# Attention with scores made once and exponentials turned by TensorE, the second map scaled and added by Pool

## The edit

Each 128-query tile now has its scores made once, with queries on the partitions, over all 1280 keys in two and a half banks. VectorE takes the maximum of the tile, and ScalarE the exponential of it straight to SBUF, with the maximum as bias and the sum of the row as a second output. TensorE then transposes the exponentials, in 5 steps per unit of 256 queries (48 units); ScalarE and VectorE make the two parts from the transposed bank. The high and low parts of the values stand side by side as 128 columns, so that two products of parts are one matmul of 256 columns; the halves are summed when the result is turned back. In the differential heads Pool scales the second map by minus lambda times the ratio of the row sums and adds it to the first, ahead of the transposes. The eight row vectors are all made before the first head, on one partition, and are read back in later stages by broadcast loads. The loops over heads are written out.

```diff
@@ pool
+            def add_maps(n, a):
+
+                q = 2 * n + a
+                pool.wait_ge(a2["c_d"], q - 2 * DU + 1)
+                for i, cols in enumerate(PIECES):
+                    pool.tensor_scalar(E1[q % 2][:, cols], E1[q % 2][:, cols], CC[:, q % 8:q % 8 + 1], None, ALU.mult).then_inc(a2["sc_d"], 1)
+                    pool.wait_ge(a2["sc_d"], 2 * (q - 2 * DU) + i + 1)
+                    pool.tensor_tensor(EX[:, q % 4, cols], EX[:, q % 4, cols], E1[q % 2][:, cols], ALU.add).then_inc(a2["add_d"], 1)
...
@@ scalar
+            def exp_big(t):
+                dst, n, q, m = exp_target(t)
+                act.wait_ge(a2["es_d"], t + 1)
+                keys = slice(256, T) if t % 2 else slice(0, 1024)
+                banks = ps[:, 3:5, :] if t % 2 else ps[:, 0:2, :]
+                act.activation(dst[:, keys], banks.rearrange("p a b -> p (a b)"), ACT.Exp, bias=NB[:, t % 4:t % 4 + 1],
+                               accum_out=SM[:, q % 8, m, 1:2]).then_inc(a2["e_d"], 1)
...
+            def step_hi(n, j):
+
+                u = NSTEP * n + j
+                act.wait_ge(a2["pt_full"], slot_step[u] + 1)
+                if u >= 3:
+                    act.wait_ge(a2["pv_mm"], u - 2)
+                act.activation(pH[:, u % 3, :], ps[:, bank(slot_step[u]), :], ACT.Copy).then_inc(a2["ph_d"], 1)
...
@@ vector
+            def maximum(t):
+                dve.wait_ge(a2["s_mm"], t + 1)
+                flat = ps[:, 0:5, :].rearrange("p a b -> p (a b)")
+                dve.tensor_reduce(NB[:, t % 4:t % 4 + 1], flat[:, T:2 * T] if t % 2 else flat[:, 0:T], AX.X, ALU.max, negate=True).then_inc(a2["mx_d"], 1)
...
+            def step_lo(n, j):
+                u = NSTEP * n + j
+                dve.wait_ge(a2["ph_d"], u + 1)
+                dve.tensor_tensor(pL[:, u % 3, :], ps[:, bank(slot_step[u]), :], pH[:, u % 3, :].bitcast(F32), ALU.subtract).then_inc(a2["pt_free"], 1)
+
...
@@ tensor
-            def max_tile(kind, G, par, j):
...
-            def scores(kind, G, par, u, first=False):
...
+            def score(t, part):
...
+                    if head < GH:
+                        kv, sl = head // (GH // GKV), 2 * head % 4
+                        pe.matmul(ps[:, b, at], QB[:, sl, cols], KB[:, kv, keys], start=True, stop=False)
+                        mm = pe.matmul(ps[:, b, at], QB[0:64, sl + 1, cols], KB[0:64, kv, keys], start=False, stop=True)
+                    else:
+                        sl = (2 * (head - GH) + m) % 4
+                        mm = pe.matmul(ps[:, b, at], QB[0:96, sl, cols], KB[0:96, sl ^ 2, keys], start=True, stop=True)
...
+            def turn_weights(n, j):
+
+                u = NSTEP * n + j
+                slot = slot_step[u]
+                if n < DU:
+                    pe.wait_ge(a2["e_d"], tile(n, 1) + 1)
+                else:
+                    pe.wait_ge(a2["add_d"], 4 * (n - DU) + (4 if j else 3))
+                slot_wait(slot)
+                for b in range(2):
+                    for a in range(2):
+                        kt = 2 * j + b
+                        mm = pe.transpose(ps[:, bank(slot), b * 256 + a * P:b * 256 + (a + 1) * P], EX[:, (2 * n + a) % 4, kt * P:(kt + 1) * P], ident[:, :])
+                mm.then_inc(a2["pt_full"], 1)
...
+            def values(u):
...
+                pe.wait_ge(a2["pt_free"], slot_step[u] + 1)
+                for b in range(2):
+                    for part, x in enumerate((pH, pL)):
+                        mm = pe.matmul(ps[:, 7, 0:256], VB[:, v % 2, 2 * j + b, :], x[:, u % 3, b * 256:(b + 1) * 256],
+                                       start=(j == 0 and b == 0 and part == 0), stop=(j == NSTEP - 1 and b == 1 and part == 1))
+                mm.then_inc(a2["pv_mm"], 1)
...
+            for n in range(UNITS):
+                for j in range(NSTEP):
+                    for t, part in scores_at(n, j):
+                        score(t, part)
+                    for r in turns_at(n, j):
+                        turn(r)
+                    if j == 3 and n:
+                        turn_back(n - 1)
+                    turn_weights(n, j)
+                    u = NSTEP * n + j - 2
+                    if u >= 0:
+                        values(u)
```

More of the change, by code:

```diff
@@ L25 @@
 ST, CT = S // P, C // P
+NSTEP = 5
 TT = ST + CT
@@ L571, in build @@
+            "pv_mm", "ot_d", "subg_in", "sub_st")}
         NROW = 8
[L572 to L583, removed]
+        HEADS = GH + DH
+        UNITS = 4 * HEADS
@@ new lines, in build, with turns_at @@
+        first_turn = {}
+        for h in range(-1, HEADS):
+            mine = turns_during(h)
+            first_turn[h] = len(turns)
+            hosts += [(h, r * 13 // max(len(mine), 8)) for r in range(len(mine))]
+            turns += mine
+        first_turn[HEADS] = len(turns)
+        def turns_at(n, j):
+            return [r for r in range(first_turn[n // 4], first_turn[n // 4 + 1]) if hosts[r][1] == (n % 4) * NSTEP + j]
+        slot_turn, slot_step, slot_back = {}, {}, {}
+        count = 0
@@ new lines, in build @@
+        for r in range(first_turn[0]):
+            slot_turn[r] = count
+            count += 1
+        for n in range(UNITS + 1):
+            for j in range(NSTEP):
+                if n < UNITS:
+                    for r in turns_at(n, j):
+                        slot_turn[r] = count
+                        count += 1
+                if j == 3 and n:
+                    slot_back[n - 1] = count
+                    count += 1
+                if n < UNITS:
+                    slot_step[NSTEP * n + j] = count
+                    count += 1
@@ L606, in _, with ended_at, begun_before, load @@
+        def ended_at(n, j):
+            return [t for t, part in scores_at(n, j) if part]
+        def begun_before(n, j):
+            return ended_at(n, j - 1) if j else (ended_at(n - 1, NSTEP - 1) if n else [])
+        block = blk.enter_context(nc.Block())
         @block.sync
         def _(sp):
+            q_v = q_dram.rearrange("(t p) (h d) -> h p t d", p=P, d=GD)
+            k_v = k_dram.rearrange("(t p) (h d) -> h p t d", p=P, d=GD)
+            dq_v = dq_dram.rearrange("(t p) (h d) -> h p t d", p=P, d=GD)
+            def load(i):
+                is_k, kind, head = loads[i]
+                if i:
+                    sp.wait_ge(a2["rep_d"], max(r for r, x in enumerate(turns) if x.load == i - 1) + 1)
+                src = k_v[head if kind is gqa else GKV + head] if is_k else (q_v if kind is gqa else dq_v)[head]
+                sp.dma_start(raw[:, 0:(TT if is_k else ST), :], src).then_inc(a2["raw_in"], 16)
@@ L615, in _ @@
                 if i == 1:
[L617 to L641, removed]
+                    sp.dma_start(racc[:, :], A["adab_rows"]).then_inc(a2["adab_in"], 16)
+                    load(0)
+                if i == 3:
+                    load(1)
+            sp.wait_ge(a2["row_out"], NROW + 1)
+            sp.dma_start(rowv_dram, racc[:, :]).then_inc(a2["rowv_out"], 16)
+            for i in range(2, len(loads)):
+                load(i)
+            sp.wait_ge(a2["pt_free"], SLOTS)
             sp.dma_start(subg[:, :], A["subg"]).then_inc(a2["subg_in"], 16)
@@ new lines, in _ @@
+            for r in range(first_turn[0]):
+                repeat(r)
+            for i in range(2):
+                split_values(i, V[:, :, i, :])
+            for j in range(NSTEP):
+                for r in turns_at(0, j):
+                    repeat(r)
+            for n in range(UNITS):
+                if n + 1 >= DU and n + 1 < UNITS:
+                    add_maps(n + 1, 0)
+                if n + 1 < UNITS:
+                    for j in range(NSTEP):
+                        for r in turns_at(n + 1, j):
+                            repeat(r)
+                if n == 4 * (GH // 2) + 6:
+                    split_values(2, DVt[:, :, 0, :])
+                if n >= DU and n % 4 == 1 and n // 4 - GH < DH - 1:
+                    split_values(n // 4 - GH + 3, DVt[:, :, n // 4 - GH + 1, :])
+                if n + 1 >= DU and n + 1 < UNITS:
+                    add_maps(n + 1, 1)
@@ L761, in _, with turn_hi @@
-            for r in range(NR):
-                hi(gqa, 0, 0, r)
-            for kind, G0, after in ((gqa, 0, dif), (dif, GH, None)):
-                for par in range(2):
-                    soft(kind, G0 + par, kind, G0 + par + 1, par, first=(G0 + par == 0))
-                with act.Fori(1, 3) as it:
-                    for par in range(2):
-                        soft(kind, it * 2 + (G0 + par), kind, it * 2 + (G0 + par + 1), par)
-                soft(kind, G0 + 6, kind, G0 + 7, 0)
-                soft(kind, G0 + 7, after, G0 + 8, 1)
+            def turn_hi(r):
+                x, slot = turns[r], slot_turn[r]
+                act.wait_ge(a2["pt_full"], slot + 1)
+                dst = (KB if x.is_k else QB)[0:x.kind.rows, x.slot, x.t0 * P:(x.t0 + x.nt) * P]
```

(171 more changed lines are left out.)

445 lines of the change are left out of this document (149 added, 296 removed).

## What the kernel has to compute

```python
GQA_HEADS, GQA_KV_HEADS, GQA_HEAD_DIM = 8, 2, 64
DIFF_HEADS, DIFF_QK_DIM, DIFF_V_DIM = 4, 32, 64

# grouped-query
s = jnp.einsum('bkgqd,bksd->bkgqs', qblk, k).astype(jnp.float32) * scale
p = jax.nn.softmax(s, axis=-1).astype(v.dtype)
o = jnp.einsum('bkgqs,bksd->bkgqd', p, v)

# differential: two maps per head, one value product
s = jnp.einsum('bhmqd,bhmsd->bhmqs', qblk, k).astype(jnp.float32) * scale
p = jax.nn.softmax(s, axis=-1)
w = (p[:, :, 0] - lam * p[:, :, 1]).astype(v.dtype)
o = jnp.einsum('bhqs,bhsd->bhqd', w, v)
```

## The kernel as it stood

| what | value |
|---|---|
| median of 3 runs | 1724.11 us (1721.46 to 1727.52) |
| the profiled execution | 1723.16 us |
| its span | 1721.2 us |
| TensorE busy, granted clock | 1454.7 us (85%), 0.92 of full speed |
| VectorE busy | 1099.8 us (64%) |
| ScalarE busy | 786.3 us (46%) |
| Pool busy | 395.1 us (23%) |

### One profiled run, no edit

How to read it: one execution, slowest core, us unless ns; L and a number is a source line. 1 busy time by engine, 2 the same in 40 slices (tenths; PEclk the granted TensorE clock), 3 DMA queues, 4 the chain that set the end, 5 groups by cost and what they waited for, 6 DMA issues and landing times. The chain is left out here.

```text
span 1721.2 us, 22166 instructions
## 1 busy us (share of the span) xinstructions
PE 1454.7 (85%) x6260; PEld 999.3 (58%) x6260; DVE 1099.8 (64%) x1691; ACT 786.3 (46%) x1187; POOL 395.1 (23%) x336
## 2 busy tenths in 40 slices
PE   7798799388999999999998984997269999999950
PEld 1676578124555555565555543785258888888840
DVE  0748862246666666689889954553655256879926
ACT  0446541203555555577777770111144145758812
POOL 0320310102233222233333220332001111111114
PEclk9999899579999999999999996987579999999985
DMA  7310210863000000001000002221265476989934
GB/s 313 121 61 26 75 53 26 310 213 85 14 10 5 14 14 14 14 15 28 14 15 14 1 1 94 98 94 66 95 273 175 120 249 224 353 312 390 364 80 195
DMA packets 86223, 199.55 MB, mean 116 GB/s; under 512 B 43648, under 2 KB 46720, under 8 KB 74000
## 3 DMA queue, kind: packets, MB, share of 16 engines
q1 hardware_dynamic: 78560, 170.92, 27.1%
q0 software_dynamic: 6512, 23.66, 5.8%
q10 hardware_dynamic: 1088, 4.19, 0.6%
HBM read 167.89 MB, written 30.87 MB: 115 GB/s over the span
## 5 line engine op out<-in xcount | busy, mean ns | idle before, releaser
L759 ACT ACTIVATE pH<-pT 128x512 fp32r<-128x512 f32 x320 | 201.4, 629 | 164.8 <-PE ps L1018 159.4
L827 DVE TENSOR_REDUCE MX<-ps 128x1 f32<-128x512 f32 (+1 forms) x384 | 213.3, 595 | 70.0 <-PE ps L975 68.4
L753 ACT ACTIVATE pT<-ps 128x512 f32<-128x512 f32 x320 | 188.1, 588 | 82.3 <-PE ps L1002 41.9
L604 DVE TENSOR_TENSOR pL<-pT,pH 128x512 fp32r<-128x512 f32 x240 | 169.3, 706 | 55.4 <-ACT pH L759 53.7
L604 POOL TENSOR_TENSOR pL<-pT,pH 128x512 fp32r<-128x512 f32 x80 | 106.1, 1326 | 307.9 <-ACT pH L759 307.9
L1018 PE MATMUL ps<-pL,Vh 128*65 128x512 f32 x320 | 133.3, 417 | 22.8 <-DVE pL L604 16.5
L972 PE MATMUL ps<-K,Q 128*128 128x512 f32 (+3 forms) x384 | 149.4, 428 | 2.9
L1462 DVE TENSOR_TENSOR wlo<-wraw,whi 128x1024 fp32r<-128x1024 f32 x112 | 133.5, 1224 | 23.4 <-ACT whi L1562 17.5
L1696 PE MATMUL ps<-whi,xTh 128*128 128x512 f32 x352 | 141.0, 401 | 4.7 <-DVE xTl L1626 4.7
L1696 PE MATMUL ps<-wlo,xTh 128*128 128x512 f32 x352 | 138.8, 394 | 0.0
L1696 PE MATMUL ps<-whi,xTl 128*128 128x512 f32 x352 | 138.5, 394 | 0.0
(11 more groups left out here) (284 smaller groups left out, 2877.4 us busy)
## 6 DMA issues: line engine op xcount, KB each, us to landing
wraw<-in_wexp SPq DMA_DIRECT2D x84, 1024.0 KB, 9.8
ring<-in_ada_w SPq DMA_DIRECT2D x16, 1024.0 KB, 6.4
wraw<-in_w_in SPq DMA_DIRECT2D x32, 256.0 KB, 3.9
adar<-in_ada_w SPq DMA_DIRECT2D x2, 3072.0 KB, 17.9
xraw<-in_xT SPq DMA_DIRECT2D x4, 1280.0 KB, 20.9
kr<-k_dram SPq DMA_DIRECT2D x16, 320.0 KB, 3.9
wring<-in_w_out ACTq DMA_DIRECT2D x4, 1024.0 KB, 7.5
xt<-in_x SPq DMA_DIRECT2D x8, 512.0 KB, 3.9
```

Source lines behind the costliest of these rows:

```text
L604: eng.tensor_tensor(pL[:, u % 2, :], pT[:, u % 2, :], pH[:, u % 2, :].bitcast(F32), ALU.subtract).then_inc(a2[name], 1)
L753: act.activation(pT[:, u % 2, :], ps[:, u % 2, :], ACT.Exp, scale=kind.scale).then_inc(a2["exp_d"], 1)
L759: act.activation(pH[:, u % 2, :], pT[:, u % 2, :], ACT.Copy).then_inc(a2["phi_d"], 1)
L827: dve.tensor_reduce(MX3[:, j, b:b + 1], ps[:, 4 + b, 0:n], AX.X, ALU.max, negate=True).then_inc(a2["max_red"], 1)
```

## Measured

Run time went up by 6.1%.

The changed kernel takes 1828.81 us (median; 1824.12 to 1832.24), the kernel before 1723.11 us in the same comparison: a ratio of 1.061 (95% interval 1.058 to 1.064), slower by 106 us. The profiled execution took 1828.78 us, its span is 1827.0 us.

What follows compares the result with a forecast made beforehand. TensorE paces attention, with four nearly equal engine loads in differential units: 349 us grouped-query plus 248 us differential, 597 for 635 us, 38 us less, some 4 us given away; predicted 1690 us, range 1635 to 1755.

Steps and rivals of the forecast that it cites:

- unit of 256 queries in the differential part: Differential attention: four engines of nearly the same load, each waiting in order, give 15.5 us; 16 units 248 us.
- The grouped-query unit: Grouped-query attention: TensorE 9.5 us plus 1.4 us of waits between engines, 10.9 us; 32 units 349 us, against 364 us.
- The term that was mis-sized: Differential attention: Pool scales 1280 columns at the rate of its copy, 1.27 us each.
- The step that was missing: Differential unit: loads of VectorE about 13 us and Pool about 11 us, four engines nearly equal, taken to give 15.5 us.
- forecast gain of 23 us in this part: Differential attention: 16 units forecast at 248 us, against 271 us before the change.
- One price in that sum: Grouped-query unit on TensorE: eight 512-column score matmuls at 0.24 us each, within a sum of 9.5 us.
- The attention of the kernel before: Attention before the change: eight maps each of about 45.5 us and 33.9 us, 635 us in all.
- 38 us of forecast gain: Whole attention stage: 597 us for 635 us, of which some 4 us is given away again.
- The way to the other side: Attention: Pool's slow scaling in the loop gives 19 us per differential unit, 1763 us in all; slower had chance 0.28.
- the ring: Differential attention: loop of maximum, exponential, ratio, scale, add, transpose; with slow scaling in it, 19 us per unit.
- the main sum: Grouped-query unit: scores, values, 20 transposes and turns on TensorE 9.5 us, plus 1.4 us of waits, 10.9 us.
- The opening: Start of the kernel: longer, and with the row vectors read back it gives away some 4 us of the gain.

## Review

### Why the prediction was wrong

The prediction said 1690 us (range 1635 to 1755); the kernel took 1828.8 us. The largest error is the unit of 256 queries in the differential part, forecast at 15.5 us and measured at 23.0 us. The grouped-query unit and the kernel before were misread too, by less.

**The main cause.** In the differential heads, Pool's scaling and adding of the second map stand in a ring: add, transposes, high parts, exponential, scores, maximum, ratio, scale, add. The unit takes 23.0 us by the trace. With both of Pool's passes left out it took 16.8 us: they cost 6.1 us per unit, 98 us over the 16 units, of the 106 us by which the kernel got slower. The stretch of all value products says the same: 619.9 us before the change, 737.1 us after it, and 634.3 us with Pool's passes left out. With the scaling alone left out the unit took 17.3 us, so Pool's add alone nearly fits.

**The term that was mis-sized.** The prediction priced the scaling of 1280 columns at the rate of Pool's copy, 1.27 us. It took 3.76 us (0.92 for 256 columns and 2.84 for 1024), and with the add (put at 3.3 us, measured 3.08 us) Pool's two passes come to 13.7 us per unit instead of 9.2. Between the two widths the scaling goes at (2843 - 921) / 768 = 2.50 ns per column and the two-input add at 2.13 ns. The Trainium skill, GPSIMD Engine Reference, section 4.1, says that one-input operations on this engine are "roughly line-rate"; the copy goes at 0.99 ns per column, this one-input scaling by a per-partition factor at 2.50 ns, slower than the two-input add, and the measurement decides. For two inputs the Trainium skill, GPSIMD Engine Reference, section 3.1, has about 2.6 cycles per element at 1.2 GHz, an estimate of 2.17 ns, and the trace agrees with its 2.13 ns.

**The step that was missing.** The prediction took the four engines as loads side by side, the largest some 13 us, plus a little for waits: 15.5 us. Pool was idle for 7.0 us of a unit, waiting for a ratio: in the unit looked at, the exponential that the ratio needs had ended 3 us earlier, but the ratio stood on VectorE behind a maximum, and that behind a score tile. With only the ratio moved ahead of the maximum the unit took 20.1 us and the kernel 1781.6 us, 47 us less. The price of the scaling alone does not explain the miss: with no scaling at all the unit was still 17.3 us. And without either of Pool's passes it was 16.8 us with VectorE busy 174 of 252 us. By the timeline each of its four score tiles goes around TensorE, VectorE and ScalarE in some 4 us; no run tested that. Sixteen such units are 269 us, where the part before took 263: of the forecast gain of 23 us in this part nothing was there to be had in this order of work.

**The grouped-query units and the kernel before.** The prediction put a grouped-query unit at 10.9 us; it took 11.7 us in the steady part and 12.0 us over all 32, which stretch over 381 us where eight maps took 356. TensorE was busy 267 of 300 us there, 10.4 us per unit where the prediction summed 9.5, and idle 1.3 us (1.4 forecast). One price in that sum was taken from another form: a 512-column product of scores at 0.24 us. In the kernel before, the products for the maxima, of the form the new scores have, already started 0.43 us apart, and so did the new ones; the 256-column products of the values, put at 0.2 us, started 0.12 us apart and gave most of that back. Why the rest is missing was not tested. The attention of the kernel before was put at 635 us from two windows and took 619.9 us, so 15 of the 38 us of forecast gain were never there.

**The way to the other side.** The prediction's own way to a slower kernel named the ring and Pool's slow scaling, but with 19 us for the unit and 1763 us for the kernel; the measured unit was 4 us longer still. It counted the slow scaling as 6.6 us more per pair of tiles, though 2.5 us of that were in the forecast already, so 4.1 us more; the scaling took 7.5 us per pair, 5.0 us more. It gave the wait for the ratio, 7 us, no term of its own. Its 11.5 us for a grouped-query unit was nearer than the 10.9 us of the main sum. The range ended at 1755 us, below even this way.

**Not the clock.** TensorE's granted clock in the differential part fell from 0.99 to 0.64, and a slow TensorE is the easy reading. Ten matmuls per unit added ahead of the wait raised it to 0.79, and the unit went from 23.0 to 22.5 us only (1818.3 us). The added matmuls take time too, so what the low clock costs by itself is an estimate: the transposes and the score tile behind Pool's add were some 1.1 us longer than at full clock, 18 us over the 16 units. TensorE waited for Pool's add, 3.35 us at one place of the unit, and the four transposes behind that wait took 1.11 us where four others of the unit took 0.63 us.

**Not the engine alone.** With scale and add as one operation on VectorE, 1.76 us per query tile instead of 6.85, the unit took 21.5 us and the kernel 1800.3 us, although Pool then had nothing to do in the ring. With the scaling alone there and the add on Pool it took 20.1 us and the kernel 1782.4 us. VectorE stands in the ring already with the maximum and the ratio, and 3.5 us of new work on it cost 4.65 us per unit. How much of the 21.5 us is the lower clock of that run (0.66, against 0.80 with neither pass) was not tried.

**The opening.** It was put on the wrong side, some 4 us longer together with the row vectors read back: the value products start 11.4 us earlier. That the first map's maxima no longer stand between the row vectors is the likely reason; no run tested it.

The sum, with the steps of each part counted in the changed kernel by the splits (VectorE's subtraction that makes the low part of a step) and by one of the value products in the kernel before: the grouped-query part 25 us longer (381 for 356), the differential part 96 us longer (360 for 264, from 772.3 to 1132.5 us and from 763.8 to 1027.9 us), the first step 17 us earlier (391.4 for 408.0; its split comes 5 us ahead of its value product), and 1 us from the last split to its product: 106 us by the unrounded numbers.

### What to carry to other kernels

Before an engine with idle time is given work, draw the ring that the work would join and add up its times, waits for in-order neighbours included: Pool was busy in only 25% of the changed kernel's span, and one stage turned on it. Price an operation by a row of the same operation and form on the same engine, not by a lighter one: Pool's copy was three times as fast as its scaling, and TensorE's score products came 0.43 us apart where others of 512 columns came 0.24 us apart. And where a short operation whose data are ready releases the slowest engine of a ring, put it first in its own engine's order: moving one ratio ahead of one maximum gave 47 us.

### What the runs showed of the hardware that was not expected

- Pool scales a float32 tile by a per-partition factor more slowly (2.84 us for 128x1024) than it adds two tiles (2.36 us). VectorE does the same scaling in 0.75 us, and scale and add in one operation in 1.28 us.
- With the scaling moved to VectorE, Pool's add of 128x256 took 1.1 us on average instead of 0.72 us; the 128x1024 add stayed at 2.36 us.
- At full granted clock in both kernels, 512-column score products that alternate between 128 and 64 rows started 0.43 us apart, and the 512-column products of the second pass over the scores (128 and 66 rows) 0.23 us apart.
- TensorE's granted clock rose as its waits shrank: 0.64 with Pool's two passes, 0.71 with the ratio moved ahead, 0.80 with neither pass, in the same part of the program; with matmuls added in a wait it was 0.79.
- Leaving work out of attention lengthened what follows attention by 67 and 69 us in the two runs, as tokens chose other experts (416 products of a kind for 352). In a kernel whose later work depends on data, such a run has to be read by its stage and not by its total.
